# Three score blocks of a delta rule copied by ScalarE and masked by GpSimd, with VectorE's work around them in another order

**Trace summary.** The page is one execution under the profiler, slowest core; times in us unless marked ns, Lnnn a source line. Parts: engine busy times, 40 slices in busy tenths (PEclk is TensorE's granted clock), DMA queues, the critical chain, the costliest instruction groups (busy, mean ns, idle before and its releaser), DMA issues.

```text
span 2730.8 us, 48570 instructions
## 1 busy us (share of the span) xinstructions
PE 2649.0 (97%) x21066; PEld 2587.9 (95%) x21066; DVE 986.2 (36%) x1489; ACT 755.2 (28%) x1078; POOL 892.0 (33%) x440
## 2 busy tenths in 40 slices
PE   8999999999889999999999999999998899999998
PEld 8999999998779999999999999999987899999998
DVE  6222201775654622210262221028656553222102
ACT  4222211422422422221242222124133142222211
POOL 5333333432111533333253333325312043333331
PEclk9999999999889999999999999999999999999999
DMA  4222222323002222222222222222230022222221
GB/s 119 70 76 77 68 77 64 91 61 108 16 3 70 63 69 77 73 71 76 71 73 69 77 75 70 75 72 77 68 94 16 10 63 85 69 77 72 75 71 68
DMA packets 356052, 188.38 MB, mean 69 GB/s; under 512 B 16330, under 2 KB 354086, under 8 KB 355912
## 3 DMA queue, kind: packets, MB, share of 16 engines
q1 hardware_dynamic: 355668, 186.25, 23.6%
q10 hardware_dynamic: 244, 0.08, 0.0%
HBM read 179.50 MB, written 6.80 MB: 68 GB/s over the span
## 4 chain that ended last, share of the span: by engine, by line
PE 89%; DVE 5%; DVEq 2%; ACT 1%; issue 1%; DMA 1%; ACTq 0%; SPq 0%; POOL 0%
PE ps L1521 26%; PE ps L1523 26%; PE ps L1522 25%; PE ps L1567 3%; PE ps L1510 1%; PE ps L2020 1%; DVE xT L1016 1%; PE ps L2036 1%; PE ps L2032 1%; DVE ps L1012 1%; DVE h_split L1036 1%; PE ps L1717 1%; DMA w_raw<-in_ffn_w_gate 1%; PE ps L1540 0%; ACT h_split L636 0%
## 5 line engine op out<-in xcount | busy, mean ns | idle before, releaser
L561 POOL TENSOR_TENSOR w_lo<-w_raw,w_hi 128x1024 fp32r<-128x1024 f32 (+1 forms) x330 | 783.6, 2376 | 1671.0 <-ACT w_hi L621 1669.9
L1521 PE MATMUL ps<-h_split,w_hi 128*128 128x384 f32 (+1 forms) x3520 | 1103.2, 313 | 10.8 <-DVEq L1496 5.0
L1523 PE MATMUL ps<-h_split,w_lo 128*128 128x384 f32 (+1 forms) x3520 | 1092.9, 310 | 0.0
L1522 PE MATMUL ps<-h_split,w_hi 128*128 128x384 f32 (+1 forms) x3520 | 1082.5, 308 | 0.0
L1521 PEld LDWEIGHTS ps<-h_split,w_hi 128*128 128x128 f32 x3520 | 661.0, 188 | 17.8 <-DVEq L1496 5.4
L1523 PEld LDWEIGHTS ps<-h_split,w_lo 128*128 128x128 f32 x3520 | 667.3, 190 | 0.0
L1522 PEld LDWEIGHTS ps<-h_split,w_hi 128*128 128x128 f32 x3520 | 662.6, 188 | 0.4
L621 ACT ACTIVATE w_hi<-w_raw 128x1024 fp32r<-128x1024 f32 (+1 forms) x330 | 342.8, 1040 | 821.1 <-DMA w_raw<-in_ffn_w_down 375.9
L1521 PE MATMUL ps<-hidden_split,w_hi 128*128 128x384 f32 (+1 forms) x1344 | 419.7, 312 | 0.0
L1523 PE MATMUL ps<-hidden_split,w_lo 128*128 128x384 f32 (+1 forms) x1344 | 416.6, 310 | 0.0
L1098 DVE TENSOR_TENSOR scratch<-ps,square_sums 128x640 f32<-128x640 f32 x176 | 144.4, 824 | 752.1 <-PE ps L1523 749.5
(11 more groups left out here) (320 smaller groups left out, 2003.8 us busy)
## 6 DMA issues: line engine op xcount, KB each, us to landing
w_raw<-in_ffn_w_gate SPq DMA_DIRECT2D x88, 512.0 KB, 3.8
w_raw<-in_ffn_w_up SPq DMA_DIRECT2D x88, 512.0 KB, 3.8
w_raw<-in_ffn_w_down SPq DMA_DIRECT2D x64, 448.0 KB, 3.6
w_raw<-in_w_in SPq DMA_DIRECT2D x42, 512.0 KB, 4.1
w_raw<-in_ffn_w_down SPq DMA_DIRECT2D x32, 512.0 KB, 3.8
w_raw<-in_w_out SPq DMA_DIRECT2D x16, 512.0 KB, 3.8
token_rows<-in_x_prompt SPq DMA_DIRECT2D x4, 512.0 KB, 5.5
k_cache<-in_cache_sb_k SPq DMA_DIRECT2D x2, 1024.0 KB, 5.7
```

The source lines that it names most:

```text
L561: nc.gpsimd.tensor_tensor(WLO[s][:, 0:n], RAW[s][:, 0:n], WHI[s][:, 0:n].bitcast(F32), ALU.subtract).then_inc(sem(f"lo_ready{s}"), 1)
L1521: MM(out, hi, mov[:, 0, cols], start=first, stop=False)
L1522: MM(out, hi, mov[:, 1, cols], start=False, stop=False)
L1523: return MM(out, lo, mov[:, 0, cols], start=False, stop=last)
```

**Starting point.**

| what | value |
|---|---|
| time, median of 3 (lowest to highest) | 2722.5 us (2722.26 to 2724.41) |
| the profiled execution: its own time, its span | 2732.62 us, 2730.8 us |
| granted TensorE clock, mean of the span | 0.987 |
| busy share of the span: TensorE, VectorE, ScalarE, GpSimd | 97%, 36%, 28%, 33% |
| chain of waits that ended last: TensorE, VectorE, VectorE's sequencer | 89%, 5%, 2% |
| TensorE clock in 40 slices, tenths | 9999999999889999999999999999999999999999 |

**Task.**

```python
def rwkv7_mixer(u, shift_prev, wkv_prev, ...):          # one of four mixers of a layer; 4 heads of 64
    ...
    def step(S, inp):                                    # S (B,H,Dh_v,Dh_k), one time step
        r_t, w_t, k_t, v_t, kk_t, a_t = inp
        s_kk = jnp.einsum('bhvk,bhk->bhv', S, kk_t)
        S = (S * w_t[:, :, None, :] - s_kk[..., None] * (kk_t * a_t)[:, :, None, :]
             + v_t[..., None] * k_t[:, :, None, :])
        return S, jnp.einsum('bhvk,bhk->bhv', S, r_t)
    S_T, ys = lax.scan(step, wkv_prev.astype(f32), seq)
    y = jnp.moveaxis(ys, 0, 1)
    mean = jnp.mean(y, axis=-1, keepdims=True)
    var = jnp.mean(jnp.square(y - mean), axis=-1, keepdims=True)
    y = ((y - mean) * lax.rsqrt(var + GN_EPS)).reshape(B, T, GROUP_W) * ln_w + ln_b
    bonus = jnp.sum(rh * kh * r_k.astype(f32), axis=-1, keepdims=True) * vh
    y = (y + bonus.reshape(B, T, GROUP_W)) * g
    return y.astype(u.dtype), u[:, -1], S_T
...
for l in range(DEPTH):                                   # DEPTH = 2, D_MODEL = 1024
    x = x + 0.5 * rmsnorm(swiglu(rmsnorm(x, g[0]), ...), g[1])
    u = rmsnorm(x, g[2]) @ w_in[l]
    y = concat([pool_mixer(u_pool), rwkv7_mixer(u_rwkv), conv_mixer(u_conv), stick_breaking(u_sb)]) @ w_out[l]
    x = x + rmsnorm(y, g[3])
    x = x + 0.5 * rmsnorm(swiglu(rmsnorm(x, g[4]), ...), g[5])
```

**Modification.** For each tile VectorE no longer masks `LR`, `KA` and `KR` out of PSUM. ScalarE copies the three blocks unmasked into their places behind its copy of the rows, and GpSimd multiplies them by the masks in place. TensorE's next scores wait for the copies, and the products that use the blocks wait for the masks. GpSimd also makes `NT`, so the masks of the last lane stand between its first and its second `NT`. On VectorE `operands(p + 1)` is split into three parts, done after the updates of levels 1, 2 and 3; the scaling of the sample states `STC` moves behind the last chunk; and in the norm the prompt's inverse spread and `normed` come earlier. TensorE turns the inverse spread ahead of six row-block products that it followed before. The order of the steps behind the shared semaphores is changed to match.

```diff
--- before.py
+++ after.py
...
                 low(out_block(l) + 3)
+                def masked(a, t):
+                    pool.wait_ge(sem("scores_copied"), l * TT + t + 1)
+                    before, upto = [TRI[:, (0 if t < PT else 2) + w, :].unsqueeze(1).broadcast_to([P, NH, CH]) for w in (0, 1)]
+                    nc.gpsimd.tensor_tensor(KR[:, t % 4], KR[:, t % 4], upto, ALU.mult)
+                    nc.gpsimd.tensor_tensor(LR[:, t % 4], LR[:, t % 4], upto, ALU.mult)
+                    nc.gpsimd.tensor_tensor(KA[:, a], KA[:, a], before, ALU.mult)
+                    pool.drain().then_inc(sem("scores_masked"), 1)
+
                 for p, lanes in enumerate(PAIRS):
+                    for a, t in lanes[:-1]:
+                        masked(a, t)
                     a, t = lanes[-1]
...
                     for v in range(1, LEVELS[p]):
+                        if v == 2:
+                            masked(a, t)
                         if v >= 2:
...
                         A(TOK[:, t % 4], PS[:, 6:8, 0:G], ACT.Copy).then_inc(sem("rows_ready"), 1)
+                        beta, kappa = [PS[:, 4:6, w * G:(w + 1) * G].rearrange("p e (g a n) -> p e g a n", g=GC, a=2) for w in (0, 1)]
+                        act.wait_ge(sem("lt_ready"), l * TT + t + 1)
+                        A(by_lane(LR[:, t % 4]), beta[:, :, :, 1, :], ACT.Copy)
+                        A(by_lane(KA[:, a]), kappa[:, :, :, 0, :], ACT.Copy)
+                        A(by_lane(KR[:, t % 4]), kappa[:, :, :, 1, :], ACT.Copy)
+                        act.drain().then_inc(sem("scores_copied"), 1)
                         return
...
                 fence().then_inc(sem("masks_cast"), 1)
-                def operands(p):
-
-                    dve.wait_ge(sem("exps_ready"), l * len(PAIRS) + p + 1)
+                def operands(p, parts=(0, 1, 2)):
+
+                    if 0 in parts:
+                        dve.wait_ge(sem("exps_ready"), l * len(PAIRS) + p + 1)
                     w = len(PAIRS[p]) * P
...
                     EP, EN, EPP = [EXPS[:, k, :, 0:w] for k in range(3)]
-                    V.tensor_tensor(BK[:, 0, :, 0:w], EN, BA[:, :, ts], ALU.mult)
-                    V.tensor_tensor(BK[:, 1, :, 0:w], EN, K_[:, :, ts], ALU.mult)
-                    V.tensor_tensor(ARS[p][:, :, 0, :], EPP, KK[:, :, ts], ALU.mult)
-                    V.tensor_tensor(ARS[p][:, :, 1, :], EP, R_[:, :, ts], ALU.mult)
+                    if 0 in parts:
+                        V.tensor_tensor(BK[:, 0, :, 0:w], EN, BA[:, :, ts], ALU.mult)
+                        V.tensor_tensor(BK[:, 1, :, 0:w], EN, K_[:, :, ts], ALU.mult)
+                    if 1 in parts:
+                        V.tensor_tensor(ARS[p][:, :, 0, :], EPP, KK[:, :, ts], ALU.mult)
+                        V.tensor_tensor(ARS[p][:, :, 1, :], EP, R_[:, :, ts], ALU.mult)
+                    if 2 not in parts:
+                        return
                     if p < 2:
...
                         q, slot = l * TT + t, t % 4
-                        tri = [TRI[:, (0 if t < PT else 2) + w, :].unsqueeze(1).unsqueeze(1).broadcast_to([P, 2, GC, CH]) for w in (0, 1)]
-                        beta, kappa = [PS[:, 4:6, w * G:(w + 1) * G].rearrange("p e (g a n) -> p e g a n", g=GC, a=2) for w in (0, 1)]
+                        tri = TRI[:, 0 if t < PT else 2, :].unsqueeze(1).unsqueeze(1).broadcast_to([P, 2, GC, CH])
+                        beta = PS[:, 4:6, 0:G].rearrange("p e (g a n) -> p e g a n", g=GC, a=2)
                         dve.wait_ge(sem("scores_in"), q + 1)
...
                                         LEV1.unsqueeze(1).unsqueeze(1).broadcast_to([P, 2, GC, CH]), ALU.mult).then_inc(sem("diagonal_read"), 1)
-                        V.tensor_tensor(by_lane(LA[:, a]), beta[:, :, :, 0, :], tri[0], ALU.mult)
+                        V.tensor_tensor(by_lane(LA[:, a]), beta[:, :, :, 0, :], tri, ALU.mult)
                         fence().then_inc(sem("lt_ready"), 1)
-                        V.tensor_tensor(by_lane(LR[:, slot]), beta[:, :, :, 1, :], tri[1], ALU.mult)
-                        V.tensor_tensor(by_lane(KA[:, a]), kappa[:, :, :, 0, :], tri[0], ALU.mult)
-                        V.tensor_tensor(by_lane(KR[:, slot]), kappa[:, :, :, 1, :], tri[1], ALU.mult)
-                        fence().then_inc(sem("scores_masked"), 1)
                         V.tensor_tensor(NT[:, 0, a], LA[:, a], every_head(LEV[:, 1, :]), ALU.mult)
...
                             fence().then_inc(sem("mv_out"), 1)
-                    if v == 1 and p + 1 < len(PAIRS):
-                        operands(p + 1)
-                    if p == 2 and v == 1:
-                        dve.wait_ge(sem("state_rhs_in"), nth(l, "state_rhs_in"))
-                        V.tensor_tensor(STC, STC, PCX[:].rearrange("p g b -> p b g").unsqueeze(3).broadcast_to([P, NSTR, GC, HD]), ALU.mult)
...
                         chain(t, c, part)
+                    v, update = divmod(k - len(PAIRS[p]), 2)
+                    if p + 1 < len(PAIRS) and update and 1 <= v <= 3:
+                        operands(p + 1, (v - 1,))
...
                 V.tensor_tensor(RH[:], PS[:, 0, 0:G], mv_rows(PT), ALU.add).then_inc(sem("rhs_ready"), 1)
+                dve.wait_ge(sem("state_rhs_in"), nth(l, "state_rhs_in"))
+                V.tensor_tensor(STC, STC, PCX[:].rearrange("p g b -> p b g").unsqueeze(3).broadcast_to([P, NSTR, GC, HD]), ALU.mult)
...
                 V.tensor_tensor(CSP[:, :, PARTS[0]], CSP[:, :, PARTS[0]], GA[:, :, PARTS[0]], ALU.mult)
+                dve.wait_ge(sem("var_root"), nth(l, "var_root"))
+                invert(slice(0, PT * NH)).then_inc(sem("inverse_rows"), 1)
                 dve.wait_ge(sem("sample_mean_in"), nth(l, "sample_mean_in"))
...
                 fence().then_inc(sem("sample_states"), 1)
-                dve.wait_ge(sem("var_root"), nth(l, "var_root"))
-                invert(slice(0, PT * NH)).then_inc(sem("inverse_rows"), 1)
+                dve.wait_ge(sem("inverse_spread"), nth(l, "inverse_spread"))
+                normed(PARTS[0], SPREADS[0]).then_inc(sem("yr_ready"), 1)
                 dve.wait_ge(sem("sample_var_root"), nth(l, "sample_var_root"))
                 invert(slice(PT * NH, TT * NH)).then_inc(sem("sample_inverse_rows"), 1)
-                dve.wait_ge(sem("inverse_spread"), nth(l, "inverse_spread"))
-                normed(PARTS[0], SPREADS[0]).then_inc(sem("yr_ready"), 1)
                 dve.wait_ge(sem("sample_inverse_spread"), nth(l, "sample_inverse_spread"))
...
                     else:
-                        pe.wait_ge(sem("scores_masked"), q)
+                        pe.wait_ge(sem("scores_copied"), q)
                         pe.wait_ge(sem("rows_ready"), q)
...
                     pe.wait_ge(sem("state_rhs_out"), nth(l, "state_rhs_out"))
+                    pe.wait_ge(sem("scores_masked"), (l + 1) * TT)
                     for c in (0, 1):
...
                         if v == 0:
-                            pe.wait_ge(sem("scores_masked"), l * TT + lanes[-1][1] + 1)
+                            pe.wait_ge(sem("scores_copied"), l * TT + lanes[-1][1] + 1)
                             pe.wait_ge(sem("rows_ready"), l * TT + lanes[-1][1] + 1)
...
                                 pe.wait_ge(sem("values_out"), nth(l, "values_out"))
+                            pe.wait_ge(sem("scores_masked"), l * TT + t + 1)
                             for h, g, e, hc, pr in heads():
...
                 end.then_inc(sem("sample_delta"), 1)
-                out_chunks(0, others[3:])
+                pe.wait_ge(sem("inverse_rows"), nth(l, "inverse_rows"))
+                for g in range(GC):
+                    for i in range(PT):
+                        end = turn(PS[:, 4 + g, i * P:(i + 1) * P], INV_ROWS[:, i * G + g * P:i * G + (g + 1) * P])
+                end.then_inc(sem("inverse_spread"), 1)
+                out_chunks(0, others[3:4])
...
                 end.then_inc(sem("sample_var_in"), 1)
+                out_chunks(0, others[4:])
                 pe.wait_ge(sem("sample_states"), nth(l, "sample_states"))
                 block_ready(b0 + 1)
-                out_chunks(1, others[:3])
-                pe.wait_ge(sem("inverse_rows"), nth(l, "inverse_rows"))
-                for g in range(GC):
-                    for i in range(PT):
-                        end = turn(PS[:, 4 + g, i * P:(i + 1) * P], INV_ROWS[:, i * G + g * P:i * G + (g + 1) * P])
-                end.then_inc(sem("inverse_spread"), 1)
+                out_chunks(1, others[:2])
                 pe.wait_ge(sem("sample_inverse_rows"), nth(l, "sample_inverse_rows"))
...
                 end.then_inc(sem("sample_inverse_spread"), 1)
-                out_chunks(1, others[3:])
+                out_chunks(1, others[2:])
```

(6 more changed lines are left out.)

**Estimate beforehand.** TensorE was taken to bound the kernel, waiting for VectorE in the delta rule and norm. Gains there less about 1 us for GpSimd summed to 7 to 8 us per layer, some 15 us in all: 2707 us, range 2697 to 2718 us.

**Outcome.** Change in run time: -0.59%.

| | before | changed |
|---|---|---|
| time, median of 5 (lowest to highest) | 2724.41 us (2722.26 to 2726.94) | 2710.74 us (2708.25 to 2712.63) |
| ratio, 95% interval | | 0.9941 (0.9924 to 0.9958) |
| the profiled execution: time, span | 2732.62 us, 2730.8 us | 2708.25 us, 2706.3 us |
| granted TensorE clock, mean of that span | 0.987 | 0.992 |

The changed kernel is faster by 13.7 us in the medians. The ratio in the table is not the quotient of these two medians, which is 0.9950 and lies inside the interval; by the ratio the gain is 16 us.

What follows compares the result with a forecast made beforehand.

Steps and rivals of the forecast that it cites:

- The sum: Over the delta rule and the norm: the terms give 7 to 8 us per layer, some 15 us in all.
- The operands of the next pass, cut in three parts: Delta rule: most of the state wait fits into VectorE's gaps, about 2 us per layer, perhaps 1 us more from `operands(1)`.
- perhaps 1 us: Delta rule: possible further gain per layer from cutting `operands(1)` in parts.
- The norm: Norm: earlier inverse spread removes TensorE's 2.5 us wait and about 1.7 us of low-clock loss, about 4 us per layer.
- The scaling of the sample states: Right-hand side waits in the delta rule: the scaling leaves the path, about 1 us per layer.
- The masks: Delta rule: GpSimd's first `NT` and masks run beside VectorE's multiplies, about 1 us lost per layer; first level gains nothing.
- ScalarE's copies hold the next scores up about as long as VectorE did: Next scores in the delta rule: ScalarE's successive copies delay them about as long as VectorE had; first level given nothing.
- The way to the other side: All three passes: masks delay GpSimd's second `NT`, holding VectorE up 2 to 3 us each; about 2729 us; slower 0.06.

**Why the prediction was right in its time, and where its terms were not.**

What made the kernel faster is the order of VectorE's work, and not the move of the masks. With the order alone, and the masks left on VectorE, the kernel took 2708.81 us against 2726.81 us, ratio 0.9939 (0.9925 to 0.9952); the whole change has 0.9941 (0.9924 to 0.9958). With the masks moved alone it was slower, ratio 1.0046 (1.0029 to 1.0062). Below, "at an equal clock" means spans read off at a mean granted clock of 0.990, from one line of span against clock fitted to all runs; pass 0, 1 and 2 are the three passes of the delta rule, the last of them the sample pass.

- **The sum.** Some 15 us faster was forecast, 2707 us in a range of 2697 to 2718 us. Measured were 2710.74 us, 13.7 us less in the medians, 16 us by the ratio and 14.7 us at an equal clock. That the sum came out so near is in part luck: the operands' term was too small by about 2 us per layer, the norm's was too large by about 1 us, and the sample states' 1 us did not show in the whole change.
- **The operands of the next pass, cut in three parts: forecast about 3 us per layer, measured 4.9.** This was the term that was too small. Alone it took 9.8 us off at an equal clock (ratio 0.9950, 0.9930 to 0.9969). TensorE's wait for the chunk's state fell from 3.5 to 0.4 us in the first layer, where about 2 us were expected to go. Pass 0, of which "perhaps 1 us" was expected, went from 26.47 to 24.58 us: a wait of TensorE of 1.7 us for the VectorE update behind the operands of pass 1 was there before and is gone. In that block one multiply had taken 1.76 us beside a GpSimd multiply, and in parts each took 0.68 or 0.69 us: the cut also moved VectorE out of the way of GpSimd, which took 1.1 us off VectorE there. In pass 1 the collision only moved, from a copy of 1.24 us to a multiply of 1.49 us. In pass 2, 1.5 us came back at a lower clock.
- **The norm: forecast about 4 us per layer, measured 3.** The mechanism was right: the wait of 2.5 us before the last row blocks went, and TensorE then ran at a clock of 1.00 where it had 0.72. The size was off, as the loss at the low clock was counted for both layers. The norm took 25.93 us in the first layer and 24.80 us in the second, and 21.99 and 21.98 us after, so in that execution only the first layer had it to give. Nor does the low clock always follow the wait: with only the sample states moved the wait of 2.5 us stayed, and the norm took 24.81 us in both layers, at a clock of 1.00. With this part alone the kernel gained 6.3 us at an equal clock.
- **The scaling of the sample states: forecast 1 us per layer.** Moved alone it took 1.1 us out of pass 2 in each layer, from 22.90 us (in the kernel with only the norm's order changed) to 21.77 us, as forecast; at an equal clock, though, its runs were only 0.3 us faster in all, and that difference stays open. In the whole change pass 2 took 23.07 and 23.29 us: a stretch at the low clock fell into it, which costs about as much (21.14 us without such a stretch and 22.70 us with one, in the two layers of the changed kernel without GpSimd's three multiplies).
- **The masks: forecast a loss of about 1 us per layer, measured 2.6 alone and 1.4 on top of the order, at an equal clock.** The second is little more than the scatter, and the ratios, 0.9941 with the masks moved and 0.9939 without, do not show it; alone the move cost some 12 us by the ratio, of which more than half goes with a lower clock whose cause is not known. The mechanism was the one named, in part at another place: GpSimd's masks ran beside VectorE's next multiplies, and not beside the operands. VectorE's `NT` and `XTR` behind the released block went from means of 426 and 418 ns to 983 and 626 ns beside GpSimd's multiplies, and with those left out, so that the three blocks are zero, the changed kernel was 4.8 us faster at an equal clock. By the Trainium skill, "SBUF — State Buffer", section "Who interferes with whom", a VectorE instruction with two inputs in SBUF contends with a GpSimd instruction that reads SBUF, and one with at most one input there, outside its two-port modes, does not. The traces agree: the masks that VectorE takes out of PSUM kept 0.42 us beside GpSimd's first `NT`, and a multiply of two SBUF operands took 1.53 us beside it.
- **What the three masks had been.** Taking them off VectorE's path freed nothing there. The three multiplies, 1.1 us in all, read PSUM, and they filled just the time in which GpSimd made its first `NT`. Taken away, they left VectorE to meet it, and the first level began no sooner: for the second lane of pass 1 TensorE waited 0.5 us before and 1.6 us after, and in the sample pass 3.0 us before and 2.9 us after.
- **ScalarE's copies hold the next scores up about as long as VectorE did.** Right: TensorE waited 1.7 us for VectorE there before, and 1.6 us for ScalarE after.
- **The way to the other side, GpSimd late with its second `NT`, did not come.** In passes 0 and 1 GpSimd was done with its masks and waited 0.27 to 0.67 us more for TensorE before the second `NT`. In the sample pass it went on to the second `NT` 0.18 us after the masks without such a wait; no wait of TensorE for GpSimd shows in the delta rule.

**What to carry to other kernels.**

Before work is taken off an engine, ask what it stood beside: a VectorE instruction that reads PSUM can be the filler that keeps the next SBUF multiply clear of GpSimd. A block of preparation in the middle of a dependent chain is cheaper in pieces behind the chain's own steps than as one lump ahead of them, even when the engine does the same work. When several changes come together, run each alone, and compare runs at the same granted clock: here one part hid a loss under the gain of another.

**What the runs showed of the hardware that was not expected.**

- A VectorE copy of only 128x16 elements took 1.24 us beside a GpSimd multiply of 1.44 us in the kernel before, and 0.17 us after the change, when it ran alone; in these rows the price is the GpSimd instruction's time and not the copy's.
- When both engines issue multiplies in SBUF one after another, they take turns: GpSimd's mask took 0.90 us instead of the 0.72 us beside a VectorE mask out of PSUM, and VectorE's multiply 0.94 us instead of 0.42.
- The same kernel on the same chip had spans from 2717.7 us at a mean granted clock of 0.993 to 2729.7 us at 0.986. One part of the change is smaller than that spread, so its ratio alone could not place it.
